# Rows of the next job in the attention's last head pair, 1/sqrt by Ln and Exp, and the residual added by GpSimd, in a hybrid encoder layer

## The chip, the cores and the metric

One Trainium2 chip, the same program on 8 cores with other data on each. The time is the device time in microseconds of the slowest core. Engines: TensorE (PE), VectorE (DVE), ScalarE (ACT), GpSimd (POOL), SyncE (SP), and DMA queues that SyncE, ScalarE and GpSimd issue to.

## The reference

An encoder layer on 8 sequences of 4096 rows and one of 16384, 1024 channels:

```
h = x * rsqrt(mean(x^2) + 1e-6) * norm_pre
q, k, v, g_attn, c_a, c_b, g_conv = split(h @ w_in)
attn = dilated_window_attention(rope(q), rope(k), v) * silu(g_attn)   # 8 heads x 64, three window patterns
u    = depthwise_conv31(c_a * sigmoid(c_b)) + conv_b                  # 512 channels
u    = silu(layer_norm(u)) @ w_pw + b_pw
y    = concat(attn, u * silu(g_conv)) @ w_out
out  = x + y * rsqrt(mean(y^2) + 1e-6) * norm_post
```

The windows reach 1024 rows to either side; RoPE turns the first 16 channels of each head.

## The kernel before, in words

Each core computes three jobs of 2048 output rows (two halves of one sequence and an eighth of the long one), with 1024 rows of halo on each side, so 4096 rows of input; where the halo lies outside the sequence, two of its eight blocks of 128 rows are left out. Rows are kept in four planes by their number modulo 4, so a tile is 128 rows of one plane.

A job has these stages, each with a barrier of all five engines in front of stages two and three (`stage_end`: each engine drains, adds to a semaphore, and waits for 5 per barrier):

1. Next rows (`a_step`, `norm_rows`, `transpose_rows`, `evict_rows`). For each of 20 tiles (24 for job 2): SyncE loads 128x1024 f32 (L343, four buffers), ScalarE squares it with a row sum (L845) and takes the root (L848), VectorE takes the reciprocal (L1059) and multiplies by it and the gain into bf16 (L1064), TensorE transposes eight 128x128 blocks (L598), VectorE evicts them to hT (L1070). With the third tile VectorE and ScalarE also build the rope tables (L1080 to L1089, two Sin at L857 and L860). For job 0 this is the head of the kernel. For jobs 1 and 2 the steps are interleaved with the output stage of the job before, from its tile 4 on (`LAG`), one row tile per output tile, and what is left over follows the last output tile.
2. Projections of the convolution branch, gating, and the rest of the rows (four or eight tiles of the outer halo). Weights come in blocks of 384 columns into two slots, `wblk[0]` and `wblk[1]`, loaded by GpSimd with a cast to bf16 (L475).
3. Convolution as banded matmuls, layer norm (statistics by matmul, Sqrt on ScalarE at L984, reciprocal of 128x512 on VectorE at L1196, then 32 elementwise operations of VectorE at L1201 and L1206), pointwise projection, values, gates, and keys and queries of the first head pair.
4. Attention: four head pairs of 24 steps, N = 0 to 95. A step is eight score matmuls (L720), one Exp over 1024 columns (L1022), one mask multiply on VectorE (L1223), eight value matmuls (L740). VectorE evicts each finished group (L1110, L1119). ScalarE takes 1/denominator by Ln and Exp (L921, L922, L925), GpSimd normalises and gates (L504, L509). In the first three head pairs TensorE also projects the keys and queries of the next pair between the steps (L609) and ScalarE evicts them (L892); SyncE moves the 16 rotated channels out and back (L402, L411). The fourth has none of this. GpSimd gathers keys of a pair in order at its step 4 (L495).
5. Output: 16 tiles. TensorE multiplies by w_out into two PSUM banks of a ring of six (L628), ScalarE squares each half with a row sum (L868), VectorE adds the two sums (L1241), ScalarE takes the root (L874), VectorE the reciprocal (L1244), VectorE scales each half into one of two output buffers `ots` (L1250) and adds the residual rows (L1257), GpSimd issues the store (L582). Before it scales tile t, VectorE waits for the store of tile t - 2; SyncE loads the residual of tile t when tile t - 4 has been added.

After the 16th store GpSimd waits for the last two stores and for the last matmuls, issues the first two weight blocks of the next job and goes into the barrier (its drain is L470).

The order on each engine is the order in which these functions are called, written out by hand; each engine works in order, and a waiting instruction holds all behind it. SyncE's queue holds row loads and residual loads in one order.

Of the kernel before, what the change touches and what calls it, by code (L numbers as in the profile page):

```python
# [30 lines left out]
NW = 12  # L31
V_LEAD = 3
LAG = 4
# [34 lines left out]
def a_steps(job):  # L68

    first, _ = a_order(job)  # L70
    return [(t, first[n - 1] if n >= 1 else None, n == 2) for n, t in enumerate(first + [None])]
# [64 lines left out]
def emit(m):  # L136
# [19 lines left out]
    with ExitStack() as st:  # L156
# [55 lines left out]
        xt = [area(15168 + 1024 * i, 1024) for i in range(4)]  # L212
        hb = [area(19264 + 512 * i, 1024, BF16) for i in range(2)]
        gpre = area(20288, 1024)
        ss = [small[:, 2 + i:3 + i] for i in range(2)]
        ptA = [PT7, PT6]
        rp_pos = area(1024, 1536)
        rp_s = area(2560, 1536)
        rp_a = area(4096, 1536)
# [14 lines left out]
        kn = area(20320, 2176, BF16)  # L234
        vz = area(21472, 768, BF16).rearrange("p (k c) -> p k c", k=4)

        gpb = area(0, 1024)
# [3 lines left out]
        ssE0 = small2[:, 32:48]  # L241
        ssE1 = small2[:, 48:64]
# [13 lines left out]
        for name in (  # L256
            "ld_c", "ld_cb", "ld_w0", "ld_w1", "ld_p0", "ld_p1", "ld_p2", "ld_p3", "ld_x0", "ld_x1", "ld_x2", "ld_x3", "ld_pos", "ld_val", "ld_gpre", "ld_gpost",
# [9 lines left out]
            "pe_out", "act_sq", "dve_out",  # L267
# [67 lines left out]
        def sync_program(e):  # L335
# [4 lines left out]
            def load_x(job, t, n):  # L340
                if n >= 4:
                    e.wait_ge(sem["dve_norm"], m.at("dve_norm", ("hb", job, n - 4)))
                e.dma_start(out=xt[n % 4], in_=x_rows(job, t[0], 128 * t[1])).then_inc(sem["ld_x%d" % (n % 4)], 16)  # L343
                m.put("ld_x%d" % (n % 4), (job, n), 16)

            def a_step(job, n):
                t, _, rope = a_steps(job)[n]
                if n == 0:
                    e.dma_start(out=gpre, in_=gpred[:, :]).then_inc(sem["ld_gpre"], 16)
                    m.put("ld_gpre", job, 16)  # L350
                if t is not None:
                    load_x(job, t, n)
                if rope:
                    e.dma_start(out=rp_pos, in_=posd[job]).then_inc(sem["ld_pos"], 16)
                    m.put("ld_pos", job, 16)

            def load_residual(job, t):
                if t >= 4:
                    e.wait_ge(sem["dve_out"], m.at("dve_out", ("ot", job, t - 4)))
# [57 lines left out]
            for n in range(len(a_steps(0))):  # L417
                a_step(0, n)
# [49 lines left out]
        def pool_program(e):  # L468
# [54 lines left out]
            for job in range(NJOB):  # L523
# [54 lines left out]
                if job + 1 < NJOB:  # L578
                    blank_rows(job + 1)
# [809 lines left out]
```

## Time and profile before

| | us |
|---|---|
| median of 3 runs | 1961.82 (1961.65 to 1965.08) |
| the profiled execution | 1962.05 |
| its span, slowest core | 1960.3 (the cores 1944.9 to 1960.3) |
| TensorE matmuls busy | 1484.1 (76%) |
| VectorE busy | 1056.7 (54%) |
| ScalarE busy | 944.4 (48%) |
| GpSimd busy | 391.3 (20%) |

The profile is of one execution, on its slowest core. Busy time is the time in which an engine had an instruction under way. In the timeline and the chain the first number is the start in us from the span's start, the second the length; "x31" is so many instructions merged; what stands behind `<-` is what ended the idle time before. The chain of waits runs back from the last instruction to what released it. `POOLq` is GpSimd's sequencer (a drain at L470), not its arithmetic. The landing of a DMA is counted from its issue to its completion.

### The profile page before, as it was taken

How to read it: one execution, taken by the hardware profiler on the slowest of the kernel's cores; microseconds unless marked ns; L12 is line 12 of the kernel's file. 1: busy time of each engine (PE TensorE's matmuls, PEld its weight loads, DVE VectorE, ACT ScalarE, POOL GpSimd, SP SyncE). 2: the span in 40 equal slices, each digit the busy share in tenths (PEclk: the TensorE clock that was granted, in tenths of full speed). 3: DMA queues.
4: the chain of work that ended last, by engine and by line, in shares of the span. 5: the costliest groups of instructions: out<-in, count | busy, mean ns of one | idle time of the engine just before them, and what ended most of it. 6: DMA issues, size and time to landing. Idle time of an engine off the chain costs nothing.

```text
span 1960.3 us, 30944 instructions; the slowest of 8 cores (1944.9 to 1960.3 us)
## 1 busy us (share of the span) xinstructions
PE 1484.1 (76%) x10568; PEld 752.9 (38%) x10704; DVE 1056.7 (54%) x1464; ACT 944.4 (48%) x1486; POOL 391.3 (20%) x347
## 2 busy tenths in 40 slices
PE   1687899788674568789978876556878998878675
PEld 1343334444442234333445443223433343444432
DVE  5653430577757855352057774785534413665846
ACT  3541543466663443253356665444615433666742
POOL 0000130144430000022013443010000301332521
PEclk9998999988797979899988878887889999899798
DMA  7433424434455753432623445575432234232446
GB/s 184 144 55 64 93 69 118 94 79 93 104 176 178 242 119 55 91 74 68 150 62 89 97 89 204 176 232 151 87 59 61 74 98 108 68 96 84 120 135 209
DMA packets 170025, 222.97 MB, mean 114 GB/s; under 512 B 87952, under 2 KB 138768, under 8 KB 168720
## 3 DMA queue, kind: packets, MB, share of 16 engines
q1 hardware_dynamic: 88128, 107.73, 19.4%
q0 software_dynamic: 40848, 59.98, 15.9%
q10 hardware_dynamic: 40896, 53.28, 8.9%
q8 instruction: 89, 1.46, 0.3%
q14 instruction: 64, 0.52, 0.1%
HBM read 189.59 MB, written 50.33 MB: 122 GB/s over the span
## 4 chain that ended last, share of the span: by engine, by line
PE 48%; DVE 15%; issue 11%; DMA 9%; ACT 7%; SPq 3%; POOL 3%; POOLq 2%; DVEq 0%; ACTq 0%
PE psall L609 26%; PE psall L640 5%; PE psall L740 5%; DMA s_AR<-s_AR 4%; PE psall L677 3%; DMA y<-s_AR 3%; PE psall L720 3%; DVE s_AR L1250 3%; DVE s_AR L1223 3%; POOLq L470 2%; PE psall L662 2%; POOL s_AR L552 2%; ACT s_AR L1022 2%; PE psall L628 2%; SPq L402 2%
## 5 line engine op out<-in xcount | busy, mean ns | idle before, releaser
L609 PE MATMUL psall<-s_hT,s_wblk 128*128 128x512 bf16 (+1 forms) x2670 | 595.0, 374 | 30.0 <-ACT s_AR L892 9.2
L609 PEld LDWEIGHTS psall<-s_hT,s_wblk 128*128 128x128 bf16 x2752 | 254.2, 100 | 313.1 <-issue 56.4
L1022 ACT ACTIVATE s_AR<-psall 128x1024 bf16<-128x1024 f32 x288 | 287.5, 1019 | 116.4 <-PE psall L720 113.9
L1223 DVE TENSOR_TENSOR s_AR<-s_AR,s_cb 128x1024 bf16<-128x1024 bf16 x288 | 267.8, 943 | 122.5 <-ACT s_AR L1022 120.7
L740 PE MATMUL psall<-s_AR 128*128 128x128 bf16 x2304 | 215.8, 245 | 97.6 <-DVE s_AR L1223 94.2
L740 PEld LDWEIGHTS psall<-s_AR 128*128 128x128 bf16 x2304 | 156.9, 109 | 152.9 <-issue 141.3
L598 PE MATMUL psall<-s_cb,s_AR 128*128 128x128 bf16 x640 | 68.0, 271 | 193.6 <-DVE s_AR L1064 176.3
L720 PE MATMUL psall<-s_AR 64*128 64x128 bf16 x2304 | 149.5, 259 | 48.7 <-DMA s_AR<-s_AR 26.1
L677 PE MATMUL psall<-s_wblk,s_hT 128*128 128x512 bf16 x618 | 151.1, 390 | 2.1 <-issue 1.4
L509 POOL TENSOR_TENSOR s_catA<-s_AR 64x512 bf16<-64x512 f32 x96 | 147.1, 1532 | 9.7
L598 PEld LDWEIGHTS psall<-s_cb,s_AR 128*128 128x128 bf16 x640 | 52.5, 121 | 217.2 <-issue 215.8
L720 PEld LDWEIGHTS psall<-s_AR 64*128 64x128 bf16 x2304 | 84.0, 108 | 132.4 <-issue 126.3
L892 ACT ACTIVATE s_AR<-psall 128x512 bf16<-128x512 f32 x128 | 76.4, 597 | 113.1 <-PE psall L609 113.1
L628 PE MATMUL psall<-s_wblk,s_catA 128*128 128x512 bf16 x370 | 103.4, 400 | 29.2 <-DVE s_AR L1250 21.9
L552 POOL CAST s_AR<-s_val 128x256 bf16<-128x256 f32 x80 | 68.6, 866 | 202.0 <-DMA vscr<-s_AR 201.8
L1132 DVE LOAD_MASK_SELECT s_AR<-s_AR x24 | 0.3, 14 | 201.4 <-DMA s_AR<-s_AR 201.4
L883 ACT ACTIVATE s_AR<-psall 128x512 bf16<-128x512 f32 x80 | 47.3, 595 | 127.2 <-PE psall L677 120.3
L1064 DVE SCALAR_TENSOR_TENSOR s_AR<-s_AR,s_small 128x1024 bf16<-128x1024 f32 x80 | 102.7, 1284 | 9.0 <-DVE s_small L1059 1.0
L845 ACT ACTIVATE s_AR<-s_AR 128x1024 bf16<-128x1024 f32 x80 | 84.0, 1050 | 40.8 <-PE psall L598 31.1
L628 PE MATMUL psall<-s_wblk,s_CH 128*128 128x512 bf16 x378 | 102.9, 395 | 0.3
L1191 DVE TENSOR_SCALAR s_AR<-psall,s_prm 128x512 f32<-128x512 f32 x48 | 36.0, 751 | 114.9 <-ACT s_AR L978 114.9
L677 PEld LDWEIGHTS psall<-s_wblk,s_hT 128*128 128x128 bf16 x640 | 59.0, 99 | 80.8 <-issue 21.4
(89 smaller groups left out, 1717.8 us busy)
## 6 DMA issues: line engine op xcount, KB each, us to landing
s_AR<-xw SPq DMA_DIRECT2D x119, 512.0 KB, 6.5
y<-s_AR POOLq DMA_DIRECT2D x48, 512.0 KB, 5.7
vscr<-s_AR SPq DMA_DIRECT2D x96, 192.0 KB, 2.2
s_AR<-vscr ACTq DMA_DIRECT2D x12, 1536.0 KB, 7.7
s_AR<-vscr ACTq DMA_DIRECT2D x12, 960.0 KB, 5.2
s_AR<-vscr ACTq DMA_DIRECT2D x12, 816.0 KB, 6.8
s_wblk<-wcv POOLq DMA_DIRECT2D x12, 768.0 KB, 11.6
s_AR<-s_AR SPq DMA_DIRECT2D x192, 48.0 KB, 2.2
```

The source lines that it names most:

```text
L509: ins = e.tensor_tensor(out=cat[64 * h:64 * h + 64], in0=f[64 * h:64 * h + 64], in1=r[64 * h:64 * h + 64], op=ALU.mult)
L552: e.tensor_copy(out=Vs[n % 3][:, :, 64:128], in_=val[:, t:t + 1].unsqueeze(2).to_broadcast([128, 4, 64])).then_inc(sem["pool_ones"], 1)
L598: ins = e.transpose(ptA[s][:, kc * 128:(kc + 1) * 128], hb[s][:, kc * 128:(kc + 1) * 128], ident_b)
L609: ins = e.matmul(ps, lhsT=wblk[slot][:, kc, c0:c0 + 128], rhs=cols(kc), start=(kc == 0), stop=(kc == 7))
L628: ins = e.matmul(PB[b4 + nh], lhsT=cat, rhs=wblk[nh][:, kc, :], start=(kc == 0), stop=(kc == 7))
L640: ins = e.matmul(PB[s % 4], lhsT=band[s][:, k, :], rhs=u4[:, s, k:k + QL], start=(k == 0), stop=(k == 8))
L677: ins = e.matmul(PB[n % 4], lhsT=hT[:, kc, r, 128 * b:128 * b + 128], rhs=wblk[0][:, kc, :], start=(kc == 0), stop=(kc == 7), skip_group_c ...
L720: ins = e.matmul(PB[2 * (N % 2) + h][:, 128 * p:128 * p + 128], lhsT=key_cols(hp, s, p)[64 * h:64 * h + 64], rhs=query_cols(hp, s, p)[64 * ...
L740: ins = e.matmul(value_out(s, p, acc_bank(hp, g, h)), lhsT=value_rows(s, p)[:, 64 * h:64 * h + 128], rhs=P[N % 3][:, 512 * h + 128 * p:512 ...
L1022: e.activation(out=P[N % 3], in_=PSALL[:, b0:b0 + 1024], func=AF.Exp, scale=0.125).then_inc(sem["act_exp"], 1)
L1064: e.scalar_tensor_tensor(out=hb[s], in0=xt[n % 4], scalar=ss[s], in1=gpre, op0=ALU.mult, op1=ALU.mult).then_inc(sem["dve_norm"], 1)
L1223: e.tensor_tensor(out=pt, in0=pt, in1=step_mask(s).unsqueeze(1).to_broadcast([128, 8, 128]), op=ALU.mult).then_inc(sem["dve_mask"], 1)
```

## The change

- Eleven of the next job's row tiles (`EARLY`) are begun in the fourth head pair: ScalarE's part of row n behind the Exp of step 75 + 2n, VectorE's multiply one step later, TensorE's transposes two steps later, the eviction three steps later. They all use PSUM bank 7. The other nine or thirteen rows ride on output tiles 2 to 10 or 2 to 14; no tail is left behind the output tiles.
- Row loads have three buffers instead of four, in the place of the even head pairs' keys and queries for the first rows of a job. SyncE issues the first one, and the gain, when the scores of head pair 2 are done and the rotated keys of pair 3 are back.
- Root and reciprocal become Ln and Exp with scale -1/2 on ScalarE, for rows, for output tiles and for the layer norm's variance.
- In the output stage ScalarE squares both halves (1024 columns) in one instruction, VectorE scales both in one, GpSimd adds the residual and issues the store.
- The rope tables are built in four pieces between the steps (output tiles 5, 6, 7 and 11; in the head of job 0 with rows 2, 3, 4 and 6); ScalarE's two Sin come behind tile 9 (row 4 in the head).
- The first weight block of each job has a tile of its own and is loaded at the end of the attention; the second and third are issued behind the last store. In job 0 three blocks are loaded at the start.
- The load of the output gain moves from the fourth head pair (ScalarE) to its end (SyncE).

```diff
+EARLY = 11
+FIRST_STEP = 3 * NSTEP + 3
+def early_tile(job, N, delay):
+    at = N - FIRST_STEP - delay
+    if job + 1 < NJOB and at >= 0 and at % 2 == 0 and at // 2 < EARLY:
+        return at // 2
+    return None
+def output_tile(job, t, delay):
+    n = EARLY + t - 2 - delay
+    if job + 1 < NJOB and EARLY <= n < len(first_tiles(job + 1)):
+        return n
+    return None
...
-        xt = [area(15168 + 1024 * i, 1024) for i in range(4)]
+        xt_first = [area(1024 * i, 1024) for i in range(3)]
+        xt_later = [area(15168 + 1024 * i, 1024) for i in range(3)]
+        wgr = area(13472, 8 * 384, BF16).rearrange("p (k n) -> p k n", k=8)
...
 (SyncE)
-                if n >= 4:
-                    e.wait_ge(sem["dve_norm"], m.at("dve_norm", ("hb", job, n - 4)))
+                if n >= 3:
+                    e.wait_ge(sem["dve_norm"], m.at("dve_norm", ("hb", job, n - 3)))
...
+                if tiles:
+                    e.wait_ge(sem["pe_score"], m.at("pe_score", (job, 3 * NSTEP - 1)))
+                    for bt in range(2):
+                        e.wait_ge(sem["rp_out%d" % bt], m.at("rp_out%d" % bt, (job, 3)))
+                    load_x(job + 1, tiles[0], 0)
+                    load_gain(job + 1)
+                    for n in range(1, EARLY + 3):
+                        load_x(job + 1, tiles[n], n)
                 e.wait_ge(sem["pe_pv"], m.at("pe_pv", (job, 3, NSTEP - 1, 1)))
+                e.dma_start(out=gpb, in_=gpostd[:, :]).then_inc(sem["ld_gpost"], 16)
                 load_residual(job, 3)
...
 (GpSimd)
-                    for w in range(2):
-                        e.wait_ge(sem["pe_out"], m.at("pe_out", (job - 1, NTE - 1, w)))
-                        load_w(job, w)
...
+                    e.wait_ge(sem["pe_pv"], m.at("pe_pv", (job, 3, NSTEP - 1, 1)))
+                    load_w(job + 1, 0)
                 for t in range(NTE):
-                    e.wait_ge(sem["dve_out"], m.at("dve_out", ("ot", job, t)))
+                    e.wait_ge(sem["dve_out"], m.at("dve_out", ("scaled", job, t)))
+                    ld = "ld_f%d" % t if t < 3 else "ld_r%d" % (t % 4)
+                    e.wait_ge(sem[ld], m.at(ld, (job, t)))
+                    e.tensor_tensor(out=ots[t % 2], in0=ots[t % 2], in1=xt2s[t % 4], op=ALU.add).then_inc(sem["pool_out"], 1)
+                    e.wait_ge(sem["pool_out"], m.at("pool_out", (job, t)))
                     e.dma_start(out=yd[job]...)
+                if job + 1 < NJOB:
+                    for w in (1, 2):
+                        e.wait_ge(sem["pe_out"], m.at("pe_out", (job, NTE - 1, w % 2)))
+                        load_w(job + 1, w)
...
 (TensorE)
+                    row = early_tile(job, N, 2)
+                    if row is not None:
+                        transpose_rows(job + 1, row)
...
 (ScalarE)
-                e.activation(out=ss[s], in_=ss[s], func=AF.Sqrt, bias=eps_rms, scale=1.0 / D).then_inc(sem["act_norm"], 1)
+                e.activation(out=ss[s], in_=ss[s], func=AF.Ln, bias=eps_rms, scale=1.0 / D).then_inc(sem["act_norm"], 1)
+                e.activation(out=ss[s], in_=ss[s], func=AF.Exp, scale=-0.5).then_inc(sem["act_norm"], 1)
...
+                e.wait_ge(sem["pe_out"], m.at("pe_out", (job, t, 1)))
+                e.activation(out=junk2s[t % 2], in_=PSALL[:, c0:c0 + 1024], func=AF.Square, accum_out=s).then_inc(sem["act_sq"], 1)
...
-                e.activation(out=rstd, in_=m2, func=AF.Sqrt, bias=eps_ln, scale=1.0).then_inc(sem["act_c2"], 1)
+                e.activation(out=rstd, in_=m2, func=AF.Ln, bias=eps_ln, scale=1.0).then_inc(sem["act_c2"], 1)
+                e.activation(out=rstd, in_=rstd, func=AF.Exp, scale=-0.5).then_inc(sem["act_c2"], 1)
...
+                    row = early_tile(job, N, 0)
+                    if row is not None:
+                        norm_rows(job + 1, row)
...
 (VectorE)
-                e.reciprocal(out=ss[s], in_=ss[s]).then_inc(sem["dve_norm"], 1)
-                done(e.reciprocal(out=rstd, in_=rstd), "rstd")
...
+                    row = early_tile(job, N, 1)
+                    if row is not None:
+                        norm_rows(job + 1, row)
+                    row = early_tile(job, N, 3)
+                    if row is not None:
+                        evict_rows(job + 1, row)
...
-                        for nh in range(2):
-                            ins = e.scalar_tensor_tensor(out=ots[s][:, nh * 512:(nh + 1) * 512], in0=PB[2 * (tt % 3) + nh], scalar=a0,
-                                                         in1=gpb[:, nh * 512:(nh + 1) * 512], op0=ALU.mult, op1=ALU.mult)
+                        e.scalar_tensor_tensor(out=ots[s], in0=PSALL[:, c0:c0 + 1024], scalar=ssE[:, tt:tt + 1], in1=gpb,
+                                               op0=ALU.mult, op1=ALU.mult).then_inc(sem["dve_out"], 1)
-                        e.tensor_tensor(out=ots[s], in0=ots[s], in1=xt2s[tt % 4], op=ALU.add).then_inc(sem["dve_out"], 1)
```

## Rows read from the trace of the kernel before

**Rows 1.** Chain of waits, whole span: start us, us, what.

```profile
...
78.43 12.92 PE psall L609 x49
...
232.31 3.37 DVE s_AR L1196
...
243.46 12.73 POOL s_AR L552
...
567.46 8.60 PE psall L628 x31
...
690.78 18.28 POOLq L470
709.78 12.98 PE psall L609 x49
...
1198.81 8.65 PE psall L628 x31
...
1349.02 12.51 PE psall L609 x49
...
1875.48 8.24 PE psall L628 x31
...
1904.39 5.42 DMA y<-s_AR
1913.27 5.38 DMA y<-s_AR
```

**Rows 2.** VectorE's timeline, output stage to job 1: start us, us, instruction.

```profile
...
657.35 1.41 DVE L1250 SCALAR_TENSOR_TENSOR s_AR<-psall,s_small,s_AR 128x512 f32<-128x512 f32 x2 [0.17 <-DVE s_small L1244]
...
663.12 1.41 DVE L1250 SCALAR_TENSOR_TENSOR s_AR<-psall,s_small,s_AR 128x512 f32<-128x512 f32 x2 [0.17 <-DVE s_small L1244]
```

**Rows 3.** Groups by line: name, shapes, count, busy us, mean ns, idle before.

```profile
...
L1022 ACT ACTIVATE s_AR<-psall 128x1024 bf16<-128x1024 f32 x288 | 287.5, 1019 | 116.4 <-PE psall L720 113.9 <-PE psall L740 1.1
...
L1064 DVE SCALAR_TENSOR_TENSOR s_AR<-s_AR,s_small 128x1024 bf16<-128x1024 f32 x80 | 102.7, 1284 | 9.0 <-DVE s_small L1059 1.0
...
L845 ACT ACTIVATE s_AR<-s_AR 128x1024 bf16<-128x1024 f32 x80 | 84.0, 1050 | 40.8 <-PE psall L598 31.1 <-DMA s_AR<-xw 9.6
...
L1257 DVE TENSOR_TENSOR s_AR<-s_AR 128x1024 f32<-128x1024 f32 x48 | 58.8, 1226 | 8.6 <-DVE s_AR L1250 8.6
L504 POOL TENSOR_TENSOR s_AR<-s_AR,s_catA 128x512 f32<-128x512 f32 x48 | 58.0, 1209 | 159.1 <-ACT s_AR L925 159.1
...
L1070 DVE COPY s_hT<-psall 128x1024 bf16<-128x1024 bf16 x80 | 54.7, 684 | 7.2 <-PE psall L598 7.2
...
L925 ACT ACTIVATE s_AR<-s_AR 128x512 f32<-128x512 f32 x48 | 30.2, 630 | 4.4
...
L848 ACT ACTIVATE s_small<-s_small 128x1 f32<-128x1 f32 x80 | 23.6, 294 | 6.0
...
L845 ACT ACTIVATION_READ_ACCUMULATOR s_AR<-s_AR 128x1 f32 x80 | 15.1, 189 | 0.0
...
L1022 ACT ACT_TABLE_LOAD x3 | 3.8, 1283 | 25.9 <-PE psall L720 25.9
```

**Rows 4.** GpSimd's timeline, fourth head pair of job 0.

```profile
...
555.87 1.15 POOL L504 TENSOR_TENSOR s_AR<-s_AR,s_catA 128x512 f32<-128x512 f32 x1 [2.35 <-ACT s_AR L925]
...
562.72 1.15 POOL L504 TENSOR_TENSOR s_AR<-s_AR,s_catA 128x512 f32<-128x512 f32 x1 [2.35 <-ACT s_AR L925]
```

**Rows 5.** The mask's line, 500 to 570 us: ns min/median/max, first and last start.

```profile
...
L1223 DVE TENSOR_TENSOR s_AR<-s_AR,s_cb x34: 675/685/4429, 499.5 to 563.6; 128x1024 bf16<-128x1024 bf16 x34
```

**Rows 6.** The y stores (L582), 628 to 690 us: landing.

```profile
...
DMA to landing us min/median/max: 4.6/6.0/7.0
```

**Rows 7.** VectorE's timeline, head of job 0.

```profile
...
69.74 1.28 DVE L1064 SCALAR_TENSOR_TENSOR s_AR<-s_AR,s_small 128x1024 bf16<-128x1024 f32 x1
...
74.29 1.28 DVE L1064 SCALAR_TENSOR_TENSOR s_AR<-s_AR,s_small 128x1024 bf16<-128x1024 f32 x1
```

**Rows 8.** The row loads (L343), 45 to 60 us: landing.

```profile
...
DMA to landing us min/median/max: 4.5/4.6/5.6
```

More of the change, by code:

```diff
@@ L65, in a_order, with first_tiles @@
     return first, later
-def a_steps(job):
-    first, _ = a_order(job)
-    return [(t, first[n - 1] if n >= 1 else None, n == 2) for n, t in enumerate(first + [None])]
+def first_tiles(job):
+    return a_order(job)[0]
+def early_tile(job, N, delay):
[8 more added lines that the diff above has]
+    return None
 def later_steps(job):
@@ L1040, in scalar_program @@
                 inverse(job, 3, 3)
-                steps = a_steps(job + 1) if job + 1 < NJOB else []
-                for t in range(max(NTE + 1, len(steps) + LAG)):
+                for t in range(NTE + 1):
                     if t < NTE:
                         out_squares(job, t)
-                    if 1 <= t <= NTE:
-                        out_root(job, t - 1)
-                    if 0 <= t - LAG < len(steps):
-                        a_step(job + 1, t - LAG)
+                    row = output_tile(job, t, 0)
+                    if row is not None:
+                        norm_rows(job + 1, row)
+                    if t == 9 and job + 1 < NJOB:
+                        rope_sines(job + 1)
         def vector_program(e):
@@ new lines, in rope_tables @@
+                if part == 1:
+                    done(e.tensor_copy(out=rp_si, in_=rp_s), "int")
+                    done(e.tensor_copy(out=rp_s, in_=rp_si), "whole")
+                if part == 2:
+                    done(e.scalar_tensor_tensor(out=rp_s, in0=rp_s, scalar=-TWO_PI, in1=rp_pos, op0=ALU.mult, op1=ALU.add), "rest")
+                    done(e.tensor_scalar(out=rp_s, in0=rp_s, scalar1=-PIS, scalar2=PIS, op0=ALU.max, op1=ALU.min), "arg")
+                if part == 3:
+                    e.wait_ge(sem["act_sin"], m.at("act_sin", ("full", job)))
+                    done(e.tensor_tensor(out=rp_a, in0=rp_a, in1=rp_a, op=ALU.mult), "sq")
+                    e.tensor_scalar(out=tabC[:], in0=rp_a, scalar1=-2.0, scalar2=1.0, op0=ALU.mult, op1=ALU.add)
+                    done(e.tensor_scalar(out=tabS[:], in0=rp_s, scalar1=sgn, scalar2=None, op0=ALU.mult), "tab")
@@ L1262, in emit @@
+                    if row is not None:
+                        norm_rows(job + 1, row)
+                    row = output_tile(job, t, 1)
+                    if row is not None:
+                        evict_rows(job + 1, row)
+                    if job + 1 < NJOB and t in (5, 6, 7, 11):
+                        rope_tables(job + 1, (5, 6, 7, 11).index(t))
         block.sync(sync_program)
```

279 lines of the change are left out of this document (131 added, 148 removed).

## Prediction

> **What bounds the kernel now.** I read the chain of waits first, then the timeline of one stage, then the groups by line for durations. The chain [rows 1] cuts the span. TensorE starts the first stage of projections at 78.4, 709.8 and 1349.0 us; the output stage begins at 567.5, 1198.8 and 1875.5. So the stretch from the first output matmul to the next job's projections is 709.8 - 567.5 = 142.3 us, then 1349.0 - 1198.8 = 150.2 us, while the last output stage, which has no next rows, needs 84.8 us to the span's end at 1960.3. Those two stretches are what the change attacks. Inside them VectorE's timeline [rows 2] shows one output tile with one next row every 663.12 - 657.35 = 5.77 us, and VectorE is full: two halves of the scaling 1.41, residual add 1.23, row multiply 1.28, eviction of transposes 0.68, and the small sums and reciprocals with their handshakes the rest [rows 2, 3]. In the last job the pace is set by something else: the two output buffers. A store leaves every second tile and the chain goes through it, 1913.27 - 1904.39 = 8.88 us for two tiles, 5.4 of it the store's landing [rows 1]. The span is 1960.3 us, its execution 1962.05, the median of the runs 1961.82, so what is summed below is taken off 1962.
>
> **Rows in the fourth head pair: +16 us, twice.** Eleven rows of the next job are issued among the steps 75 to 95 of the attention. Each adds to ScalarE a square 1.05, its read 0.19, and Ln and Exp at 0.29 each, 1.82 and with handshakes 1.9 us; to VectorE 1.28 + 0.68; to TensorE eight transposes; to SyncE's queue loads of 512 KB. Now four steps take 562.72 - 555.87 = 6.85 us [rows 4]. ScalarE holds in them four Exp at 1.02 (0.95 back to back) and one inverse of three parts at 0.63 [rows 3], 5.7 us, so it has 1.1 to spare and needs 3.8 more for two rows: 9.5. VectorE has four masks at 0.69 [rows 5], one group eviction and two rows: about 9, and it must wait in order for ScalarE's Exp of the row before the next mask. I take 9.7 for a block, 2.9 more, for the four blocks from step 80 on: 11.5. Steps 75 to 79 have two evictions more on VectorE and the long mask (4.43 against 0.69 [rows 5]): 3 more. The first row's load waits on SyncE behind the rotated keys of this head pair, and ScalarE stands before it in order: 1.5. Bounds: nothing (all in idle time) and 11 x (1.9 + 1.96) = 42. I take 16, near ScalarE's count, because all four engines' queues are in order. What goes with it: the later eight or twelve rows behind the last output tile.
>
> **Residual add on GpSimd, one store per buffer.** VectorE loses the add, the sum, the reciprocal and half an issue: per tile and row 1.28 + 1.28 + 0.68 = 3.2 us, so it no longer sets the pace. What is late next is the buffer: scaling 1.28, GpSimd's add, the issue, the landing, and only then the scaling two tiles later. GpSimd multiplies 512 columns in 1.21 us [rows 3], so 1024 take 2.4. The add cannot be shorter than 1.21, the half-width row. As upper end I keep 4.5, because GpSimd can be held off by VectorE: a small cast took 12.73 us beside VectorE's back-to-back 512-column operations on two SBUF operands [rows 1], and in the other direction a mask took 4.43. Issue after the own wait: 0.5. Landing 5.4 in the last job [rows 1], 6.0 with row loads beside it [rows 6]. Without a row: 1.28 + 0.1 + 2.4 + 0.5 + 5.4 + 0.1 = 9.8 for two tiles. With a row: VectorE starts the row multiply (two SBUF operands) right behind the scaling, before GpSimd gets going, and the add stands behind it, +1.2, and the landing +0.6: 11.5.
>
> On this the Trainium skill, "GPSIMD Engine Reference", section "Engine selection", speaks against the change: an elementwise add belongs on VectorE, GpSimd is about twice as slow with two inputs; its "Performance versus the Vector engine" has about 2.6 cycles an element at 1.2 GHz, an estimate of 2.2 us for 1024. The rows agree on the ratio, 2.4 against the 1.23 that VectorE takes [rows 3]; by the page's figure each cycle would be 0.2 shorter and the sum 4 us lower.
>
> **The stretches.** Thirty-one matmuls, two tiles, take 8.6 us [rows 1], so tile 0 is there after 5 us, its square over both halves, Ln and Exp take 1.9 (no Sqrt table load, no trip over VectorE): first scaling at 7. The first buffer cycle I take at 13.5, since the first weights (now in their own tile) are issued by GpSimd just before and its queue of descriptors works on them about 9 us (two loads and the wait for them took 18.28 + 1.8 us [rows 1]). To job 1, rows 11 to 19 ride on tiles 2 to 10: four cycles at 11.5 and two at 9.8. 7 + 13.5 + 46 + 19.6 = 86.1 to the scaling of tile 14; tile 15 follows 4.5 later, its store leaves 4.5 after that, 95.1. Then GpSimd issues the second and third weights and drains: before, most of this 20 us lay beside the tail of rows; now nothing lies beside it, and the stage barrier waits for GpSimd. 95.1 + 0.5 + 20 + 0.7 = 116.3, against 142.3: -26. To job 2, with thirteen rows, six cycles at 11.5: 7 + 13.5 + 69 + 9 + 21.3 = 119.8 against 150.2: -30.4. The rope tables, now in pieces, go into VectorE's idle time; their Sin, with its table load and the way back, stands 5.5 us in ScalarE's queue, which is more than a tile ahead. I book nothing; if that lead is missing, 3 us each.
> The gain load moved to the end of the attention is issued before tile 0 and is needed 7 us later: nothing.
>
> **The last job.** No rows: the second buffer's chain is 10.5 + 7 x 9.8 + 1.2 for one longer store, then 4.5 and a landing of about 4: 88.4 against 84.8, +4.
>
> **1/sqrt of the convolution's variance.** VectorE's reciprocal 3.37 on the chain [rows 1] becomes an Exp of 0.63 [rows 3]: 2.7 a job, three times, -8. ScalarE needs one table load there as before, if Ln and Exp share a table; in the attention they alternate, and there are only three loads at the Exp's line [rows 3], so they do. What follows (VectorE's scaling of 16 groups) starts earlier by as much, so it arrives.
>
> **The head of job 0: +11 us.** Rows came in pairs every 74.29 - 69.74 = 4.55 us [rows 7], 2.28 each, with four buffers. Now three: a load leaves when the row three earlier is multiplied, and its own path is 4.6 landing [rows 8], then 1.24 + 0.6 + 1.28 and handshakes, 8.1 for three rows, 2.7 each. Twelve rows after the tables lose 0.42 each: 5. The fourth load no longer leaves at once but after the first row, behind a third weight load; and ScalarE takes the Sin before row 5, so VectorE idles for the Sin and for row 5's square, longer than now for the Sin alone: 6 by judgement, most of one landing of that load. Bounds -5 (the stall goes, loads keep up) and +16.
>
> **Sum.** 32 - 26 - 30.4 + 4 - 8 + 11 = -17.4: 1962.05 - 17.4 = 1944.6, forecast **1944**.
>
> **The rivals.** Mine (0.47): 1930 to 1957.
> A, the rows hide better (0.25): ScalarE idles 1.1 us of each 6.85 and more in the early steps; if rows fill that and VectorE never stands behind ScalarE, a head pair costs 8, not 16 (-16); if the add never waits for the row multiply, ten cycles save 1.2 (-12); the head loses 4 (-7). 1909. Against it: in-order queues, and the 12.73 us cast.
> B, the buffer cycle becomes the bound everywhere (0.20), slower: there are seven cycles in each of three jobs, 21, and the gain of 17.4 is gone at 0.83 us more per cycle. If the add takes 3.6 us, for it is held by VectorE's two-input operations or the reads are slower than those of the multiply, +25: 1970. For it: GpSimd's rows spread widely under VectorE's load. Against it: only one such operation follows a scaling.
> C, it cancels (0.08): the attention costs 25 a head pair because the first loads land late beside the value loads: 1962.
>
> **Numbers.** What a measurement of this kernel can tell from no change is 0.2%, 4 us: 1958 to 1966. Faster: mine nearly whole and A, 0.73. Same: C's core and edges, 0.07. Slower: B and C's rest, 0.20. The range from 1907 to 1970 leaves out about 2 in 10; the likeliest case's own is 1930 to 1957.
>
> **What would show it.** The stretch from the first output matmul to the next projections: 116 and 120 us; in it y stores of one buffer 11.5 apart with rows and 9.8 without, GpSimd's add 2.4 (longer beside row multiplies), a GpSimd drain of 18 us last on the chain. The fourth head pair longer by 16, with ScalarE over 90% busy. First projections at 89 instead of 78.4. No reciprocal of 128x512. I am wrong if the add takes over 3.2 us, if the fourth head pair grows by less than 10 or more than 22, or if the drain lies beside other work.

## The result, and the profile after

The changed kernel takes **1937.1 us** (median of 4 runs, 1934.2 to 1946.4) beside 1961.7 (1961.4 to 1965.1) for the kernel before: ratio **0.9879, 95% interval 0.9843 to 0.9914**, so 24.6 us less (by the interval 17 to 31). Forecast were 1944 us, with the likeliest case at 1930 to 1957. A ratio leaves out the executions in which one die (four of the cores) ran over 1% longer than the other at a lower granted clock; where that befell most executions (e3), or a pair of cores ran some 25 us longer in executions that the ratio still holds (e6, e9), the table below is read instead.

Read the chain of waits first, as in [rows 1]. This is the chain of the kernel after (core 6, span 1936.8 us): start us, us, what.

```profile
...
89.43 17.14 PE psall L650 x72
...
533.17 10.90 DMA s_AR<-xw
...
596.04 6.04 PE psall L669 x16
...
621.30 9.16 DMA y<-s_AR
633.64 2.43 DVE s_AR L1131
640.45 2.44 DVE s_AR L1134
647.62 3.24 DVE s_AR L1137
...
670.31 3.58 DVE s_AR L1141
...
680.52 5.18 DMA y<-s_AR
...
698.65 3.05 DMA y<-s_AR
701.77 10.59 POOLq L499
712.70 17.81 PE psall L650 x72
...
1208.25 5.32 PE psall L669 x16
...
1316.88 11.30 POOLq L499
1328.42 17.16 PE psall L650 x72
```

L650 is the projections' matmul, L669 the output matmul, L499 GpSimd's drain at the border of two jobs, L1131 to L1141 the four pieces of the rope tables on VectorE. The projections start at 89.4, 712.7 and 1328.4 us instead of 78.4, 709.8 and 1349.0. The gain is in the stretches from the output matmul to the next projections; the head and the attention give more than half of it back. And the stretch that was bound by VectorE now goes through y's stores at its start and its end; between 630.5 and 677.5 us the chain holds no store and goes mostly through VectorE's row work and the rope pieces.

One core is not enough to weigh 2 us: the cores of one execution differ by up to 7 us in a stretch (390.3 to 397.7 in job 0's convolution to output). So the table has the **median over the eight cores** of each profiled execution, every stretch taken from the first matmul of a kind to the first of the next kind in that core's timeline (the last from the first output matmul to the issue of the last y store). All stretches not shown (projections to convolution) differ by at most 1.3 us between the kernels.

```
us                       head   conv->output          output->next      last output
                                job 0  job 1  job 2   job 0   job 1     to last issue
before                   77.8   377.9  378.9  410.1   141.8   150.1      80.2
after                    88.6   392.6  390.1  406.6   115.3   119.2      81.8
e1 rstd only             78.0   374.7  373.9  406.6   140.9   149.2      80.6
e2 four row tiles        83.0   392.8  389.8  406.1   114.8   119.1      82.9
e3 loads early           88.2   390.6  390.4  406.6   113.8   118.9      82.3
e4 add on VectorE        88.2   391.5  391.2  406.4   108.4   111.3      73.9
e5 three output tiles    88.8   392.1  389.8  406.4   108.2   110.5      66.6
e6 no early rows         88.4   373.9  373.9  406.5   130.4   138.9      82.7
e7 VectorE busy          89.2   395.1  389.4  406.9   115.5   120.7      81.8
e9 e4 and e5             88.8   392.8  390.8  406.6   103.5   111.3      62.3
e10 weights later        88.9   391.5  390.1  406.8   105.2   109.3      82.4
e11 all                  81.0   390.9  390.7  406.3    91.2   100.5      62.3
e12 all, seven rows      81.2   385.6  385.8  406.6   101.9   102.5      62.3
```

Before to after: head +10.8; convolution to output +14.7, +11.2, -3.5; borders -26.5, -30.9; last output +1.6; together -22.6 of the 24.6 measured.

How the output stage goes now: GpSimd's timeline of job 0 beside row work, and of the last job.

```profile
...
617.56 3.18 POOL L617 TENSOR_TENSOR s_AR<-s_AR 128x1024 f32<-128x1024 f32 x1 [4.92 <-DVE s_AR L1296]
621.30 0.57 POOL L620 DMA_DIRECT2D y<-s_AR  x1 [0.56 <-POOL s_AR L617]
...
632.06 3.18 POOL L617 TENSOR_TENSOR s_AR<-s_AR 128x1024 f32<-128x1024 f32 x1 [4.57 <-DVE s_AR L1296]
635.80 0.57 POOL L620 DMA_DIRECT2D y<-s_AR  x1 [0.56 <-POOL s_AR L617]
...
1858.88 2.35 POOL L617 TENSOR_TENSOR s_AR<-s_AR 128x1024 f32<-128x1024 f32 x1 [2.94 <-DVE s_AR L1296]
```

The add takes 2.35 us alone and 3.18 beside the row multiply, which starts 0.30 us ahead of it on VectorE; the issue is 0.56 behind the add. From store to store of one buffer pass 635.80 - 621.30 = 14.5 us. VectorE in the same stretch stands idle for the store, and what it starts while GpSimd adds takes longer:

```profile
...
621.67 1.29 DVE L1296 SCALAR_TENSOR_TENSOR s_AR<-psall,s_small,s_AR 128x1024 f32<-128x1024 f32 x1 [2.54 <-DMA y<-s_AR]
622.87 1.28 DVE L1112 SCALAR_TENSOR_TENSOR s_AR<-s_AR,s_small 128x1024 bf16<-128x1024 f32 x1
624.06 0.68 DVE L1120 COPY s_hT<-psall 128x1024 bf16<-128x1024 bf16 x1
630.56 1.28 DVE L1296 SCALAR_TENSOR_TENSOR s_AR<-psall,s_small,s_AR 128x1024 f32<-128x1024 f32 x1 [5.81 <-DMA y<-s_AR]
...
633.55 2.51 DVE L1131 TENSOR_SCALAR s_AR<-s_AR,s_prm 128x1536 f32<-128x1536 f32 x1
...
644.55 1.28 DVE L1296 SCALAR_TENSOR_TENSOR s_AR<-psall,s_small,s_AR 128x1024 f32<-128x1024 f32 x1 [0.59 <-DVE s_AR L1135]
...
665.70 2.21 DVE L1112 SCALAR_TENSOR_TENSOR s_AR<-s_AR,s_small 128x1024 bf16<-128x1024 f32 x1 [1.42 <-ACT s_small L898]
```

The first rope operation takes 2.51 us here. In the kernel before, with no add on GpSimd, it took 1.01:

```profile
...
610.66 1.01 DVE L1080 TENSOR_SCALAR s_AR<-s_AR,s_prm 128x1536 f32<-128x1536 f32 x1
```

GpSimd's add of 632.06 ends at 635.24, and the rope operation that began at 633.55 ends 0.8 us later: it has waited for the add. All nine rope operations together take 16.8 to 16.9 us in job 0, on every core, against 10.3 before, and the row multiply of 665.70 takes 2.21 us against 1.28.

The groups by line say the same over the whole span (busy us, mean ns, idle before it and its releaser): 103.8 us of VectorE's waiting before the scaling end at a y store, against 22.1 in the kernel before (first line).

```profile
...
L1250 DVE SCALAR_TENSOR_TENSOR s_AR<-psall,s_small,s_AR 128x512 f32<-128x512 f32 x96 | 67.7, 746 | 27.5 <-DMA y<-s_AR 22.1 <-DVE s_small L1244 4.9
```

```profile
...
L617 POOL TENSOR_TENSOR s_AR<-s_AR 128x1024 f32<-128x1024 f32 x48 | 126.9, 2644 | 88.7 <-DVE s_AR L1296 88.4
...
L1112 DVE SCALAR_TENSOR_TENSOR s_AR<-s_AR,s_small 128x1024 bf16<-128x1024 f32 x80 | 105.8, 1322 | 85.4 <-ACT s_small L898 85.4
...
L1296 DVE SCALAR_TENSOR_TENSOR s_AR<-psall,s_small,s_AR 128x1024 f32<-128x1024 f32 x48 | 61.6, 1284 | 135.3 <-DMA y<-s_AR 103.8 <-ACT s_small L921 29.4 <-DVE s_AR L1135 0.8
```

### The profile page after: what moved, and what is told of

It is laid out like the page before. It is cut to its first block, busy times and chain, and to the rows that moved or that the text cites. A ratio compares the mean times of both kernels' runs of the same rounds, so it can differ in the third digit from the quotient of the medians.

```text
span 1936.8 us, 30798 instructions; the slowest of 8 cores (1928.0 to 1936.8 us)
## 1 busy us (share of the span) xinstructions
PE 1496.2 (77%) x10704; PEld 753.7 (39%) x10704; DVE 976.9 (50%) x1189; ACT 956.6 (49%) x1518; POOL 512.7 (26%) x395
## 3 DMA queue, kind: packets, MB, share of 16 engines
q1 hardware_dynamic: 88560, 109.30, 19.5%
## 4 chain that ended last, share of the span: by engine, by line
PE 49%; DVE 12%; DMA 12%; ACT 9%; issue 8%; POOL 4%; POOLq 3%; SPq 2%; ACTq 0%; DVEq 0%
PE psall L650 27%; DMA y<-s_AR 6%; PE psall L681 5%; PE psall L781 5%; PE psall L718 4%; PE psall L761 3%; DMA s_AR<-xw 3%; DMA s_AR<-s_AR 3%; POOL s_AR L617 3%; DVE s_AR L1271 3%; POOLq L499 3%; ACT s_AR L1070 2%; PE psall L703 2%; DVE s_AR L1112 1%; ACT s_AR L892 1%
## 5 line engine op out<-in xcount | busy, mean ns | idle before, releaser
L650 PE MATMUL psall<-s_hT,s_wblk 128*128 128x512 bf16 (+1 forms) x2416 | 538.2, 376 | 15.5 <-ACT s_AR L938 9.3
L650 PEld LDWEIGHTS psall<-s_hT,s_wblk 128*128 128x128 bf16 x2416 | 223.8, 100 | 270.4 <-issue 44.1
L644 PE MATMUL psall<-s_cb,s_AR 128*128 128x128 bf16 x640 | 63.9, 260 | 163.0 <-DVE s_AR L1112 138.6
L617 POOL TENSOR_TENSOR s_AR<-s_AR 128x1024 f32<-128x1024 f32 x48 | 126.9, 2644 | 88.7 <-DVE s_AR L1296 88.4
L1296 DVE SCALAR_TENSOR_TENSOR s_AR<-psall,s_small,s_AR 128x1024 f32<-128x1024 f32 x48 | 61.6, 1284 | 135.3 <-DMA y<-s_AR 103.8
L669 PE MATMUL psall<-s_wblk,s_catA 128*128 128x512 bf16 x384 | 108.0, 407 | 15.8 <-DVE s_AR L1296 12.7
L583 POOL CAST s_AR<-s_val 128x256 bf16<-128x256 f32 x80 | 59.5, 755 | 199.3 <-DMA vscr<-s_AR 198.7
L650 PE MATMUL psall<-s_hT,s_AR 128*128 128x512 bf16 (+1 forms) x336 | 69.8, 368 | 54.5 <-POOLq L499 53.3
L539 POOL TENSOR_TENSOR s_AR<-s_AR,s_catA 128x512 f32<-128x512 f32 x48 | 58.8, 1224 | 190.4 <-ACT s_AR L971 190.3
L669 PE MATMUL psall<-s_wblk,s_CH 128*128 128x512 bf16 x384 | 105.6, 400 | 0.0
```

What stands on the lines that cost most here:

```text
L617: e.tensor_tensor(out=ots[t % 2], in0=ots[t % 2], in1=xt2s[t % 4], op=ALU.add).then_inc(sem["pool_out"], 1)
L644: ins = e.transpose(pt[:, kc * 128:(kc + 1) * 128], hb[s][:, kc * 128:(kc + 1) * 128], ident_b)
L650: ins = e.matmul(ps, lhsT=w[:, kc, c0:c0 + 128], rhs=cols(kc), start=(kc == 0), stop=(kc == 7))
L669: ins = e.matmul(PB[b4 + nh], lhsT=cat, rhs=wblk[nh][:, kc, :], start=(kc == 0), stop=(kc == 7))
```

## The experiments

Each experiment is an edit of the kernel before (e1) or of the kernel after (all others). The text in a quotation frame is what was expected before it ran.

**e1: only the convolution's reciprocal root.**

```diff
--- before
+++ e1
-activation(out=rstd, in_=m2, func=AF.Sqrt, bias=eps_ln)   # ScalarE
-reciprocal(out=rstd, in_=rstd)                            # VectorE
+activation(out=rstd, in_=m2, func=AF.Ln, bias=eps_ln)     # ScalarE
+activation(out=rstd, in_=rstd, func=AF.Exp, scale=-0.5)   # ScalarE
```

> The kernel before with one edit: the conv variance's reciprocal root comes from Ln and Exp on ScalarE, and VectorE's reciprocal is gone; nothing else changes. The prediction's step 5 gives 2.7 us for each of three jobs: 1961.8 - 8 = 1953.7 us, ratio 0.9959. Rival: Ln needs a function table of its own ahead of it in the kernel before, where Sqrt had one too, and a table load of about 1.3 us more would leave some 4 us of gain, 1957.7 us.

Measured: ratio 0.9936 (0.9912 to 0.9959), 8 to 17 us less; the table has -3.2, -5.0 and -3.5 in the three jobs, 11.7. There is one table load, as before, and none at the Exp. ScalarE's timeline of e1:

```profile
...
231.95 1.28 ACT L984 ACT_TABLE_LOAD   x1 [0.94 <-DVE s_AR L1197]
233.24 0.72 ACT L984 ACTIVATE s_AR<-s_AR,s_small 128x512 f32<-128x512 f32 x1
234.06 0.63 ACT L987 ACTIVATE s_AR<-s_AR 128x512 f32<-128x512 f32 x1
```

The Trainium skill, "ScalarE: Activation LUTs", section "Table sets: the hidden batching unit", has Ln and Exp in one set with a single load; the trace agrees, 1.28 us once. The rival (a second load) falls. What brought the 0.5 to 2.3 us a job above 2.7 stays open. The small casts of GpSimd come to mind: one of them lay 12.73 us beside VectorE's chain in [rows 1], and on e1's slowest core, in job 0, each takes under 1 us:

```profile
...
246.34 0.43 POOL L552 CAST s_AR<-s_val 128x256 bf16<-128x256 f32 x1 [3.38 <-DMA vscr<-s_AR]
249.19 0.79 POOL L552 CAST s_AR<-s_val 128x256 bf16<-128x256 f32 x1 [2.42 <-DMA vscr<-s_AR]
```

But in job 0 of e1 five of the eight cores do have such a cast, of 8.7 to 9.2 us, and their stage is as long as that of the three without (medians 374.8 and 374.3 us). In the kernel after they are there again too (three casts, 9.41 us from 256.17). So whether a cast is held or not does not move e1's stage.

**e2: a fourth row tile in the first head.**

```diff
--- after
+++ e2
-if n >= 3: wait hb(n - 3)      # job 0, first tiles
+if n >= 4: wait hb(n - 4)
```

> The kernel after, with a fourth row tile in the head of job 0 alone, so that the load of a row waits for the row four back and not three back. If the missing buffer is what makes ScalarE wait for row loads in the head, the first projections start at 84 us and not at 89.4, and the time is 1932. Rival: the row loads are late because of the three weight loads and the Sin stand-off, and the fourth buffer brings under 2 us.

Measured: 0.9861 (0.9836 to 0.9885), 1933.2 us; head 83.0 against 88.6, -5.6, where the prediction's step had 5 for the lost buffer. The rival (under 2 us) falls. In the ratio the step cannot be told from the kernel after. VectorE's timeline of e2, rows in pairs again: 60.63 to 65.21 is 4.58 for two, as in [rows 7].

```profile
...
60.63 1.28 DVE L1124 SCALAR_TENSOR_TENSOR s_AR<-s_AR,s_small 128x1024 bf16<-128x1024 f32 x1 [0.93 <-ACT s_small L910]
...
65.21 1.28 DVE L1124 SCALAR_TENSOR_TENSOR s_AR<-s_AR,s_small 128x1024 bf16<-128x1024 f32 x1 [0.90 <-ACT s_small L910]
```

**e3: row loads ahead of the rope scatter's landing.**

```diff
--- after
+++ e3
 # SyncE
 wait pe_score(job, 71)
-wait rp_out0, rp_out1 (job, 3)
 load_x(job + 1, tiles[0], 0)
 # ScalarE, ahead of the first early row
+wait rp_out0, rp_out1 (job, 3)
```

> The kernel after, with the first row loads of the next job no longer behind the landing of the last rope scatter on SyncE (ScalarE waits for that scatter before its first row). In job 0 ScalarE stands 7.9 us for the first row's load. If the load was late because it was issued late, it is issued 4 to 6 us earlier and the stand shrinks by as much: 1932 us. Rival: the load lands late because the value loads of the same time (960 and 816 KB) hold the DMA engines; then it is issued earlier and lands at the same time, and the time stays at 1937.

Measured: 0.9866 (0.9841 to 0.9891). ScalarE's stand at the first row is 3.45 us on e3's slowest core, against 7.89 on that of the kernel after, and the load goes out at 528.0 and not at 533.2:

```profile
...
544.15 1.06 ACT L892 ACTIVATE s_AR<-s_AR 128x1024 bf16<-128x1024 f32 x1 [7.89 <-DMA s_AR<-xw]
```

```profile
...
538.11 1.06 ACT L890 ACTIVATE s_AR<-s_AR 128x1024 bf16<-128x1024 f32 x1 [3.45 <-DMA s_AR<-xw]
```

(the kernel after, then e3). So the late issue made the stand longer; the landing itself still takes 10 us there, from 528.0 to 538.1, against 10.9 in the chain above. But the 7.9 was one core's: over the eight cores the stand's median falls from 3.3 to 1.2 us in job 0, and the stage gets 2.0 us shorter; in job 1 it falls from 1.2 to 0.6, and the stage stays. In the time nothing can be told.

**e4: the add back on VectorE**, GpSimd only stores.

```diff
--- after
+++ e4
-gpsimd.tensor_tensor(out=ots, in0=ots, in1=xt2s, op=add)
+vector.tensor_tensor(out=ots, in0=ots, in1=xt2s, op=add)   # right behind the scaling
```

> The kernel after, with the residual add back on VectorE right behind the scaling; GpSimd only stores. A tile's way from scaling to landed store gets shorter by GpSimd's 2.34 us or more less VectorE's 1.2 us, while VectorE carries 16 x 1.2 = 19 us more per job. If the two-tile buffer cycle is the bound of the output stage (my theory), the cycle falls by about 1.5 us, 12 us over eight cycles in the last job, and less in the first two where VectorE then fills the step: 1925 us or so. Rival: VectorE is the bound beside the rows, and each of the first two jobs loses up to 10 us: 1945.

Measured: 0.9776 (0.9745 to 0.9807), 1918.9 us. -6.9, -7.9 and -7.9 in the three output stages. VectorE carries 37 us more in all and the kernel is 18 us faster: where the add stands decides, not VectorE's load. In the last job, with no rows, that is the path through the buffer. In the first two e4 takes away two things at once: the longer path, and the holding of VectorE by GpSimd's add, as the nine rope operations take 10.3 us in both jobs again (16.9 and 16.5 in the kernel after). No run tells these two apart. The last job's timeline, GpSimd's queue in e4, 4.3 us a tile over 1864.36 to 1911.74 (11 tiles later):

```profile
...
1864.36 0.53 POOL L615 DMA_DIRECT2D y<-s_AR  x1 [4.00 <-DVE s_AR L1297]
1868.56 0.53 POOL L615 DMA_DIRECT2D y<-s_AR  x1 [3.66 <-DVE s_AR L1297]
...
1911.74 0.53 POOL L615 DMA_DIRECT2D y<-s_AR  x1 [2.42 <-DVE s_AR L1297]
```

The rival (VectorE the bound) falls. The rule of the Trainium skill that the prediction weighed, "GPSIMD Engine Reference", section "Engine selection", holds here in time and not only in duration.

**e5: three output tiles, add on GpSimd.**

```diff
--- after
+++ e5
-ots = [area(10240 + 1024 * i, 1024) for i in range(2)]
+ots = [area(10240 + 1024 * i, 1024) for i in range(2)] + [area(20448, 1024)]
-if tt >= 2: wait st_y(job, tt - 2)
+if tt >= 3: wait st_y(job, tt - 3)
```

> The kernel after, with the add on GpSimd as there, but three output tiles instead of two, so that a scaling waits for the store three tiles back. If the cycle of two tiles (scaling, add, issue, landing) is the bound of the output stage, it is gone: in the last job a tile then costs what TensorE needs, 3.5 us by its sixteen matmuls, and not 4.9, which is 16 x 1.3 = 20 us less; in the first two jobs VectorE with rows takes over at some 5.5 us a tile, 10 us less each: 1897 us. Rival: GpSimd itself is the bound (3.2 us of add beside VectorE's work, 0.56 of issue and the waits between), and less than half of that comes: 1920.

Measured: 0.9711 (0.9633 to 0.9788), 1908.6 us; -7.1, -8.7, -15.2. GpSimd's timeline in the last job: 3.51 us a tile, no gap. The engine that adds is now the pace, level with TensorE's 3.5.

```profile
...
1868.52 0.57 POOL L620 DMA_DIRECT2D y<-s_AR  x1 [0.56 <-POOL s_AR L617]
1869.11 2.36 POOL L617 TENSOR_TENSOR s_AR<-s_AR 128x1024 f32<-128x1024 f32 x1
1872.03 0.57 POOL L620 DMA_DIRECT2D y<-s_AR  x1 [0.56 <-DVE s_AR L1296]
1872.62 2.38 POOL L617 TENSOR_TENSOR s_AR<-s_AR 128x1024 f32<-128x1024 f32 x1
```

In the last job the two-tile cycle was the bound: 15.2 us of the 20. In the first two it was a part of it. Of the 40 us that I gave it in all, 31 came in the table, 28.5 in time; the rival (less than half of it) falls.

**e9: both.** The edits of e4 and e5 together.

> The add on VectorE and three output tiles together, else the kernel after. With the add on VectorE and two tiles the last job's tile took 4.3 us; without the buffer wait TensorE's 3.5 us are left: 12 us less than 1919. In the first two jobs VectorE's own work with a row and a part of the rope tables, 6.65 us a tile, stays the bound there, 4 us less each: 1900. Rival, if VectorE's load decides: three tiles with the add on GpSimd beat this by over 5 us.

Measured: 0.9698 (0.9601 to 0.9794), a wide interval; the table has -11.8, -7.9 and -19.5 against after, and six of the profiled cores have spans of 1887.4 to 1893.7 (1900 expected). In the last job TensorE now runs without a gap, a tile every 1862.32 - 1858.86 = 3.46 us in its timeline, so nothing but matmuls is left there. Over e5 it brings 4.7, nothing (0.8 the other way), and 4.3, so the rival (e5 ahead by over 5) falls. Job 1 gains less than job 0. In it no scaling waits for a store on any core, and it carries four rows more: four times 1.28 + 0.68 on VectorE are 7.8 us, an estimate, and the two borders differ by 111.3 - 103.5 = 7.8. So VectorE's work is the likely bound there; no run took the four rows away.

**e6: no early rows.**

```diff
--- after
+++ e6
-EARLY = 11
+EARLY = 0
-for t in range(NTE + 1):                    # output loops, all engines
+for t in range(max(NTE + 1, rows + 3)):     # rows = 20 or 24
```

> The kernel after, without the eleven early rows: all 20 (24) rows of the next job start in the output stage, one a tile from the third tile on, and the output loop runs on until they are done. The fourth head pair should get back its 16 to 20 us in each of two jobs, and the stretch from the first output matmul to the next projections should become 7 (11) row steps longer than 16 tiles, at 5.5 us a step while tiles last and some 2.7 us behind them: about +30 and +40 less what the stores no longer cost. Net: 1960 by this, so the early rows earn about 25 us. Rival: the early rows only move the time, and without them it is within 8 us of 1937.

Measured: ratio 0.9889 (0.9793 to 0.9984), too wide to part it from the kernel after; its two shortest executions took 1935.1 and 1936.3 us, those of the kernel after 1934.2 and 1935.8. By the table the early rows cost 18.7 and 16.2 us in the attention and give back 15.1 and 19.7 at the borders: 34.9 against 34.8. The expectation (25 us) fell, the rival held: the early rows only **move** the time here, where the output stage has two output tiles and the add on GpSimd.

**e7: VectorE busy beside the weight loads.** Output unused.

```diff
--- after
+++ e7
+for i in range(12):      # VectorE, behind the last scaling of jobs 0 and 1
+    vector.tensor_tensor(out=spare, in0=gpb, in1=xt2s[1], op=mult)
```

> The kernel after, with twelve multiplications of 128x1024 from SBUF to SBUF (1.2 us each, one behind the other, the result unused) on VectorE behind the last scaling of the first two jobs, thus beside the time in which GpSimd issues two weight loads and drains. In the kernel after, 13 us pass from the first load's issue to the drain's end, in the kernel before 20, with VectorE busy beside it in the latter alone. If VectorE's work slows GpSimd there, the 13 us become 18 to 20. Rival: the drain waits for the loads' data alone, and stays at 13 us; then VectorE's 15 us of multiplications end at about the same time and the next job starts at most 3 us later.

Measured: 0.9862 (0.9766 to 0.9958). The drain hardly minds: from the first weight load's issue to the next projections pass 711.21 - 695.60 = 15.6 and 1329.85 - 1313.44 = 16.4 us, with 17.8 us of multiplications beside, against 13.5 and 15.3; borders in the table +0.2 and +1.5. My theory, that VectorE's two-operand work slows GpSimd's loads from 13 to 20 us, fell. What differs is the traffic. Windows from the first weight load to the next projections, before and after (stretch, its length, busy us of each engine, granted clock, DMA share, GB/s):

```profile
...
689.90:709.80 19.90, 5.67 (x47) 4.34 (x47) 11.42 (x17) 5.78 (x12) 1.76 (x2) 0.50 0.91 161
```

```profile
...
699.20:712.70 13.50, 0.00 (x0) 0.03 (x1) 0.25 (x1) 0.00 (x0) 1.79 (x3) 0.50 0.90 155
```

Both run at one rate with the DMA engines 0.9 busy. 19.9 x 161 is 3.2 MB, 13.5 x 155 is 2.1 MB: before, three row loads (512 KB each, 1.60 of the 3.21 MB) shared the way with the two weight loads (768 KB each), which landed after 15.3 us in the median; after, nearly nothing but those and the last store, and they landed after 9.5. In e10 the same two loads go beside four row loads, with none of these multiplications on VectorE, and take 14.3.

**e10: weight loads behind the stage's end.**

```diff
--- after
+++ e10
 # GpSimd, border of two jobs
-wait pe_out; load_w(job + 1, 1); load_w(job + 1, 2)
 stage_end(k)
+wait pe_out; load_w(job, 1); load_w(job, 2)
```

> The kernel after with one edit: at the two borders between jobs GpSimd issues the second and third weight load of the next job behind the stage's end and not ahead of it; the first group's weights have lain in their own tile since the head pair. In the kernel after 13 and 15 us pass from the first of these issues to the next projections, with the DMA engines 0.90 and 0.83 busy at 155 and 137 GB/s. If the drain waits for the loads' data, the border shrinks to the landing of the last store, 3 to 7 us, and each of two borders gives 8 us: 1921. Rival: the drain's 10 us are its own or the last store's, and the time stays at 1937.

Measured: 0.9788 (0.9761 to 0.9815), 1922.5 us; borders -10.1 and -9.9. The chain of e10 at the first border: the store's landing and a drain of 2.26 us, and the projections start.

```profile
...
690.70 3.90 DMA y<-s_AR
694.67 2.26 POOLq L499
697.28 17.30 PE psall L650 x72
```

The drain had waited for the loads: at the first border of the kernel before and of the kernel after it ends 1.2 us behind the landing of the second load on every core, and without loads it takes 2.26 us. The rival falls. And the projections do not miss them (projections to convolution 108.8 and 108.0 us, in the kernel after 109.1 and 108.1): the first group runs from its own tile.

**e11: everything that helped.** e2, e3, e9, e10, and in job 0's head too the second and third weight load behind the stage's end.

> What helped, together: the add on VectorE, three output tiles, a fourth row tile in the first head, row loads before the rope scatter has landed, and the second and third weight load behind the stage's end in all three jobs. From the add on VectorE with three tiles, 1893 on undisturbed cores: 6.7 us and some 3 for the lighter start in the head, 3 for the row loads, 2 x 8 for the borders gives 1867. If the borders do not give (see the run with that edit alone), 1882.

Measured: **0.9515 (0.9485 to 0.9545), 1868.2 us** (1867 expected), 95 us under the 1963.7 that the kernel before took beside it, and 69 under the kernel after. Head -7.6, borders -24.1 and -18.7, last output -19.5. The effects add up: e9 and e10 together had -21.9 and -17.8 at the borders.

**e12: the same with seven early rows.**

> The same with seven early rows for each next job, not eleven. An early row costs 1.6 us in the fourth head pair (17 to 20 us over eleven, from the run without early rows); the four rows that move meet an output stage with VectorE at some 4.4 us and TensorE at 3.5 to 4 us a tile and cost about 1 us each there: some 2.5 us less for each of two jobs, 5 us under the run with eleven. Rival: rows in the output stage cost as much as in the head pair, as with two tiles and the add on GpSimd, and the two kernels tie within 3 us.

Measured: 0.9518 (0.9494 to 0.9542), 1869.4 us. Attention -5.3 and -4.9 against e11, borders +10.7 and +2.0. A tie, as the rival said, but a sum of unlike parts: in job 0 the four rows cost twice what they free, in job 1 less than half. Why was not tried.

## Why the prediction came out as it did

**The stretches came out within 3 us each, three terms inside them did not.** The forecast of -17.4 met -24.6, of which the table shows -22.6. In the table: the head +10.8 (predicted +11); the convolution's root and the fourth head pair together +14.7 and +11.2 (16 - 2.7 = 13.3 twice), job 2 -3.5 (-2.7); the borders -26.5 and -30.9 (-26 and -30.4); the last output stage +1.6, to the last issue as to the end of the span (+4 predicted; its last cycle took 7.9 us and not 9.8, and its last four stores landed after 3 us). The 2.4 us of the last stage and 2.1 of job 1's head pair are the larger part of what came below the forecast. But that the borders agree is luck: the way to the last store's issue came out longer than predicted (99.3 us against 95.1 in job 0, over eight cores), and the drain shorter.

**The fourth head pair.** Blocks of four steps take 9.67 us (567.11 to 576.78 at the inverse's line), predicted 9.7 and 6.85 before [rows 4]. The sign that I named for it holds too: over two whole blocks ScalarE is busy for 17.53 of 19.30 us, 91% (in the second of them 91% on every core), and VectorE for 80%. Only behind its last row does ScalarE stand, 4.33 of 9.70 us busy, waiting for VectorE's last group eviction. So ScalarE is nearly full, as the sum had it, and two rows cost a block 9.67 - 6.85 = 2.8 us (2.9 predicted).

```profile
...
567.10:586.40 19.30, 11.99 (x152) 8.74 (x152) 15.36 (x21) 17.53 (x30) 9.66 (x6) 0.76 0.61 190
586.40:596.10 9.70, 4.04 (x41) 3.08 (x42) 7.75 (x9) 4.33 (x8) 3.96 (x3) 0.68 0.46 144
```

**The two-tile cycle.** Term missed: on the slowest core, in job 0, the first cycle took 12.8 us (13.5 predicted), those with rows 14.5, 14.0, 12.0 and 11.0 (11.5), those without 11.2 and 9.7 (9.8); together 85.2 and not 79.1. The add was right alone (2.35 against 2.4); beside the row multiply it is 0.84 longer, about what the multiply still has to run when the add starts, and not the 1.2 that I took. What was too small first is the landing: 6.7 median and up to 9.5 between 600 and 690 us, where [rows 6] had 6.0. It explains the second cycle, whose store of 621.30 landed after 9.2 us (14.5 us against 11.5); that row loads of 512 KB going out in the same time are the reason is argued, not shown. In the last job the first buffer's cycle was 9.6 to 9.9, as predicted.

**The rope pieces.** Term missed: I booked them at nothing, in VectorE's idle time. In the third cycle the store of tile 4, issued at 635.80, had landed at 642.6, and tile 6 was scaled at 644.55, behind L1135 of the second piece. Tile 11 waits for the last piece in the same way, and GpSimd adds tile 12 only behind tile 11: the sixth cycle, 11.2 and not 9.8. These two cycles hold 3.9 of the 6.1 us. On all eight cores the scalings of tiles 6, 7 and 11 of job 0 wait for no store, as VectorE comes to them straight from a rope piece, and the third and sixth cycle have medians of 14.0 and 11.2 us. The pieces grew long through the change itself: GpSimd's add holds them, 16.9 us in all against 10.3 with the add on VectorE (e4).

The Trainium skill, "GPSIMD Engine Reference", section "Key points", has the two engines contend when VectorE's instruction has two SBUF inputs or runs in a 2-port perf mode. The row multiply has two SBUF inputs, the scaling (one input in PSUM) has not, and the trace agrees: an add that starts while the row multiply runs takes 3.18 us, one behind the scaling alone 2.35. It goes both ways: VectorE's row multiply takes 2.21 us and not 1.28 where GpSimd's add was first.

**The drain.** Term missed the other way: 20 us predicted, 13 and 15 measured. I took it from [rows 1] and held it for the loads' own duration. e7 rules out VectorE's work as the main reason, and the windows fit bytes over a full set of DMA engines: half of these bytes (1.60 of 3.21 MB) were row loads that the change had moved away. A duration of a transfer was carried over without asking what shared the way.

**The head.** Predicted were 5 us for the lost buffer and 6 by judgement for what follows from the weight load and the Sin. e2 gives 5.6 for the buffer, and 5.2 are left; in e11, with two weight loads later, 2.0 of these go too.

**Where the gain came from.** The prediction summed early rows and output stage as one package and got the package right. It did not see that the rows' part is zero (e6: 34.9 against 34.8). What remains is in e6 against before: -11.4 and -11.2 at the borders, -4.0, -5.0 and -3.6 in the stage with the root, +10.6 in the head. At the borders that is VectorE's relief of reciprocals, sums and split scalings and the first weights in their own tile, together; no run parts them. And one part of the change is a loss: the add on GpSimd costs 18 us of what the rest brought (e4).

**The rivals.** A (1909) needed the head pair at +8: it was +18 by e1's stage (392.6 - 374.7) and +16 in job 1. B had the right object in part: e5 shows that the buffer cycle bound the last stage, and shared the first two with VectorE's rope pieces. In job 0 the cycles were 6.1 us over the prediction, 0.87 each, B's point of break-even (0.83). But the last job's was not, and the drain paid back 7 us of each of the other two. C needed 25 us in the head pair.

**What stays open.** Why the landing of a store rises to 9.5 us was not tried apart (no run took the row loads' traffic away alone). No run moved the rope pieces or parted their share from the buffer's. And e1 brought more than the reciprocal's 2.7 us a job.

## What to carry to other kernels

When a stage is bound by a buffer's cycle (write, add, issue, landing), an operation taken off a full engine onto a slower one makes the cycle longer: first add a buffer, then look who is full. Read both engines' rows where they work side by side: GpSimd's add cost its own time and 6.6 us more in VectorE's rope operations of job 0. Moving work from a stage into an earlier one pays only if that stage has room in the order in which its engines wait, not just idle time; price both ends, as the run without it does. And GpSimd's drain was here a wait for the bytes of its loads: loads that the next step does not need can be issued behind the barrier, where they cost nothing in e10.

## What the hardware showed unexpectedly

The DMA engines were 0.90 busy at 155 GB/s in the border, while over the output stage (596 to 712.7 us) they moved 197 GB/s at a share of 0.68: a high share is no sign of much data. GpSimd's drain ended only with its loads (10.59 us with two of them in flight, 2.26 with none), 1.2 us behind the second landing. And GpSimd and VectorE hold each other, whichever came first: the add goes from 2.35 to 3.18 us behind a row multiply, a rope operation of one operand from 1.01 to 2.51 behind an add, and a chain of 512-column operations on VectorE held one cast of 0.4 us for 8.7 to 12.7 us, until the chain was done.
